# Expert weights laid out by half the rows of a pair of experts instead of by expert

## The diff under test

The pieces keep their size, number and order. A gate or up piece now holds one half of the rows (four of the eight 128-row tiles) of both experts; a down piece holds one half of the columns of both. TensorE waits for each piece where its half begins, and releases it where its half ends. ScalarE's wait for the first half of the down result uses that release instead of a semaphore of its own. The host packs the weights accordingly. A branch that runs only where an expert has over 64 tokens reads the same layout in more transfers.

```
             j, k = divmod(i - ATT_PIECES, PAIR_PIECES)
-            return (w_eg, w_eu, w_ed)[k // 2][l, 2 * j + k % 2]
+            return (w_eg, w_eu, w_ed)[k // 2][l, j, k % 2]
...
                     i = ATT_PIECES + PAIR_PIECES * j + k0
-                    arrived(i)
-                    arrived(i + 1)
-                    w2 = [slot8(i), slot8(i + 1)]
                     for k in range(KT):
+                        part, kp = divmod(k, KT // 2)
+                        if kp == 0:
+                            arrived(i + part)
+                            w2 = home(l, i + part).rearrange("p (a k n) -> p a k n", a=2, n=DE)
                         if b == 0 and k in (0, KT // 2):
                             pe.wait_ge(s["xg_ready"], cum(l, "xg_ready", 2 * j + (2 if k else 1)))
                         for a in range(2):
                             m = mm(ps[a * CAP:(a + 1) * CAP, b, :], xg[:, k, a * CAP:(a + 1) * CAP],
-                                   w2[a][:, k, :], start=(k == 0), stop=(k == KT - 1))
-                            if k == KT - 1:
-                                m.then_inc(piece_used, 1)
+                                   w2[:, a, kp, :], start=(k == 0), stop=(k == KT - 1))
+                        if kp == KT // 2 - 1:
+                            m.then_inc(piece_used, 1)
...
                 i = ATT_PIECES + PAIR_PIECES * j + E_DOWN
-                arrived(i)
-                arrived(i + 1)
-                w2 = [slot(i, D), slot(i + 1, D)]
                 pe.wait_ge(s["actT_ready"], cum(l, "actT_ready", j + 1))
                 for half in range(2):
+                    arrived(i + half)
+                    w2 = home(l, i + half).rearrange("p (a f n) -> p a f n", a=2, n=512)
                     for f in range(FT):
                         for a in range(2):
                             m = mm(ps[a * CAP:(a + 1) * CAP, 5 + half, :], actT[:, f, a * CAP:(a + 1) * CAP],
-                                   w2[a][:, f, half * 512:(half + 1) * 512],
-                                   start=(f == 0), stop=(f == FT - 1))
-                            if f == FT - 1 and half == 1:
-                                m.then_inc(piece_used, 1)
-                    if half == 0:
-                        m.then_inc(s["down_half"], 1)
+                                   w2[:, a, f, :], start=(f == 0), stop=(f == FT - 1))
+                    m.then_inc(piece_used, 1)
...
-                act.wait_ge(s["down_half"], cum(l, "down_half", j + 1))
+                used(act, l, ATT_PIECES + E_DOWN, j)
...
+    def row_halves(a):
+
+        a = A(a).reshape(DEPTH, PAIRS, 2, 2, KT // 2, P, DE)
+        return a.transpose(0, 1, 3, 5, 2, 4, 6).reshape(DEPTH, PAIRS, 2, P, -1)
+
+    def column_halves(a):
+
+        a = A(a).reshape(DEPTH, PAIRS, 2, FT, P, 2, 512)
+        return a.transpose(0, 1, 5, 4, 2, 3, 6).reshape(DEPTH, PAIRS, 2, P, -1)
```

More of the change, by code:

```diff
@@ L179 @@
     th_ready=PAIRS, act_ready=PAIRS, act_turned=PAIRS, actT_ready=PAIRS, pick_turned=PAIRS - STORED,
-    pickT_ready=PAIRS - STORED, down_half=PAIRS, y_act=PAIRS, y_dve=PAIRS, scattered=4 * (PAIRS - STORED),
+    pickT_ready=PAIRS - STORED, y_act=PAIRS, y_dve=PAIRS, scattered=4 * (PAIRS - STORED),
     added=4 * (PAIRS - STORED), weighted=1, dest_ready=1, y_stored=16 * STORED, yg_in0=32, yg_in1=32, yg_added=4,
@@ L346, in build_trunk @@
             xg_ready th_ready act_ready act_turned actT_ready pick_turned pickT_ready y_act y_dve
-            scattered added down_half weighted dest_ready y_stored yg_in0 yg_in1 yg_added
+            scattered added weighted dest_ready y_stored yg_in0 yg_in1 yg_added
             nx_sq nx_half nx_ms nx_rstd nx_xn nx_xn_dve nx_turned nx_hT_dve nx_hT_act
@@ L865, in pe_layer @@
                 with pe.Fori(0, NG * EPG * FT) as q:
-                    pe.wait_ge(over[l]["over_ld"], 48 * q + 48)
+                    pe.wait_ge(over[l]["over_ld"], 80 * q + 80)
                     for b, w in ((0, ow_gate), (1, ow_up)):
@@ L1079, in act_layer @@
             with act.If(act.value_load(most_i[0:1, 0:1], min_val=0, max_val=SEQ) > CAP):
-                with act.Fori(0, NG * EPG) as e:
-                    for f in range(FT):
-                        act.wait_ge(over[l]["over_x"], FT * e + f + 1)
+                with act.Fori(0, PAIRS) as j:
+                    for q in range(2 * FT):
+                        a, f = divmod(q, FT)
+                        act.wait_ge(over[l]["over_x"], 2 * FT * j + q + 1)
                         for dst, w in ((ow_gate, w_eg), (ow_up, w_eu)):
[L1085 to L1088, removed]
+                            for h in range(2):
+                                act.dma_start(dst[:, h * KT // 2:(h + 1) * KT // 2, :],
+                                              w[l, j, h].rearrange("p (a k n) -> p a k n", a=2, n=DE)
+                                              [:, a, :, f * P:(f + 1) * P]).then_inc(over[l]["over_ld"], 16)
+                        act.dma_start(ow_down.rearrange("p (h n) -> p h n", h=2),
+                                      w_ed[l, j].rearrange("h p (a f n) -> p h a f n", a=2, n=512)[:, :, a, f, :]
+                                      ).then_inc(over[l]["over_ld"], 16)
+                        act.wait_ge(over[l]["over_g"], 4 * FT * j + 2 * q + 1)
                         A(o_th, ps[:, 0, 0:SEQ], ACT.Tanh, scale=0.5).then_inc(over[l]["over_t"], 1)
@@ L1731, in columns @@
         return a.reshape(d, r // P, P, n).transpose(0, 2, 1, 3).reshape(d, P, -1)
-    def experts(a):
-        a = A(a)
-        return columns(a.reshape(DEPTH * NE, a.shape[2], a.shape[3])).reshape(DEPTH, NE, P, -1)
+    def row_halves(a):
[4 more added lines that the diff above has]
+        return a.transpose(0, 1, 5, 4, 2, 3, 6).reshape(DEPTH, PAIRS, 2, P, -1)
     def halves(a):
@@ L1760 @@
         "w_out": halves(w_out), "w_cmp_k1": columns(w_cmp_k1), "w_cmp_v1": columns(w_cmp_v1),
-        "w_expert_gate": experts(w_expert_gate), "w_expert_up": experts(w_expert_up),
-        "w_expert_down": experts(w_expert_down),
+        "w_expert_gate": row_halves(w_expert_gate), "w_expert_up": row_halves(w_expert_up),
+        "w_expert_down": column_halves(w_expert_down),
         "w_ple_gate": halves(w_ple_gate), "w_ple_proj": columns(w_ple_proj),
```

## The program it belongs to

```
# D_MODEL 1024, D_EXPERT 512, SEQ 256, 16 experts, DEPTH 2
for g in range(N_GROUPS):
    gate_g = where(gsel == g, local, 0)               # routing weights of the tokens
    sl = slice(4 * g, 4 * (g + 1))
    a = silu(einsum('td,edh->teh', tok, w_gate[sl])) * einsum('td,edh->teh', tok, w_up[sl])
    y = y + einsum('teh,ehd->td', a * gate_g[..., None], w_down[sl])
```

## Where the time went without the edit

| what | value |
|---|---|
| median of 3 runs | 889.7 us (889.48 to 892.03) |
| the profiled execution, its own time | 891.8 us |
| its span in the trace | 889.6 us, mean granted clock 0.984 |
| TensorE (PE) busy | 839.2 us, 94% |
| weight load (PEld) busy | 465.6 us, 52% |
| VectorE, ScalarE, GpSimd busy | 31%, 17%, 3% |
| HBM read, mean over the span | 259.95 MB, 297 GB/s |

### One profiled run, no edit

The page is one execution under the profiler, slowest core; times in us unless marked ns, Lnnn a source line. Parts: engine busy times, 40 slices in busy tenths (PEclk is TensorE's granted clock), DMA queues, the critical chain, the costliest instruction groups (busy, mean ns, idle before and its releaser), DMA issues.

```text
span 889.6 us, 10206 instructions
## 1 busy us (share of the span) xinstructions
PE 839.2 (94%) x4164; PEld 465.6 (52%) x4164; DVE 272.8 (31%) x864; ACT 147.8 (17%) x400; POOL 26.1 (3%) x33
## 2 busy tenths in 40 slices
PE   5999999889999999999999999997999999999996
PEld 4887574454444434434488856645444344424342
DVE  2411482232121233232241118604211123313234
ACT  2010382200000000001211007702000000000010
POOL 2000000000000010000020000000000000100000
PEclk9999999979999999999999999997999999999998
DMA  9895205729999999999335822084699999999701
GB/s 380 347 360 200 103 1 227 271 74 424 429 430 425 428 423 427 427 428 422 111 145 203 339 95 95 13 336 172 262 423 430 427 425 430 423 427 428 328 1 47
DMA packets 21200, 262.09 MB, mean 295 GB/s; under 512 B 3005, under 2 KB 3005, under 8 KB 5536
## 3 DMA queue, kind: packets, MB, share of 16 engines
q1 hardware_dynamic: 18848, 254.72, 69.3%
q10 hardware_dynamic: 1152, 5.24, 1.5%
q0 software_dynamic: 1152, 1.46, 0.5%
HBM read 259.95 MB, written 4.19 MB: 297 GB/s over the span
## 4 chain that ended last, share of the span: by engine, by line
PE 77%; DMA 14%; DVE 4%; issue 3%; ACT 1%; POOL 0%; POOLq 0%; DVEq 0%; ACTq 0%
PE ps L797 19%; PE ps L503 12%; DMA ring<-w_expert_up_dram 10%; PE ps L836 9%; PE ps L699 6%; PE ps L752 6%; PE ps L510 5%; PE ps L903 5%; DMA costs<-w_expert_up_dram 4%; PE ps L761 3%; PE ps L634 2%; PE ps L643 1%; PE ps L884 1%; PE ps L525 1%; PE ps L633 1%
## 5 line engine op out<-in xcount | busy, mean ns | idle before, releaser
L797 PE MATMUL ps<-ring,work 128*64 128x512 f32 x736 | 197.8, 598 | 7.7 <-DMA ring<-w_expert_up_dram 7.7
L797 PEld LDWEIGHTS ps<-ring,work 128*64 128x64 f32 x736 | 65.0, 138 | 107.8 <-issue 107.6
L503 PE MATMUL ps<-hT,ring 128*128 128x256 f32 x464 | 102.9, 384 | 1.2 <-DVE hT L1220 1.2
L503 PEld LDWEIGHTS ps<-hT,ring 128*128 128x128 f32 x464 | 89.1, 193 | 14.5 <-issue 2.4
L836 PE MATMUL ps<-ring,work 128*64 128x512 f32 x288 | 70.9, 595 | 0.0
L752 PEld LDWEIGHTS ps<-work,hT 128*128 128x128 f32 x512 | 64.4, 206 | 12.3 <-issue 12.3
L797 PE MATMUL ps<-costs,work 128*64 128x512 f32 x160 | 70.4, 593 | 0.0
L752 PE MATMUL ps<-work,hT 128*128 128x128 f32 x512 | 68.0, 293 | 0.7 <-DVE work L1463 0.7
L797 PE MATMUL ps<-work 128*64 128x512 f32 x128 | 56.0, 592 | 1.9 <-DMA costs<-w_expert_up_dram 1.9
L699 PE MATMUL ps<-ring,hT 128*128 128x512 f32 x128 | 56.3, 596 | 1.4 <-ACT hT L1013 1.4
L836 PE MATMUL ps<-work 128*64 128x512 f32 x224 | 56.7, 595 | 0.0
(11 more groups left out here) (208 smaller groups left out, 804.8 us busy)
## 6 DMA issues: line engine op xcount, KB each, us to landing
ring<-w_expert_up_dram SPq DMA_DIRECT2D x24, 2048.0 KB, 24.3
ring<-w_expert_gate_dram SPq DMA_DIRECT2D x22, 2048.0 KB, 23.2
ring<-w_expert_down_dram SPq DMA_DIRECT2D x18, 2048.0 KB, 30.0
work<-w_expert_down_dram SPq DMA_DIRECT2D x14, 2048.0 KB, 24.3
ring<-w_in_dram SPq DMA_DIRECT2D x10, 2048.0 KB, 11.8
costs<-w_expert_gate_dram SPq DMA_DIRECT2D x6, 2048.0 KB, 28.9
ring<-w_out_dram SPq DMA_DIRECT2D x4, 2048.0 KB, 8.7
work<-w_expert_gate_dram SPq DMA_DIRECT2D x4, 2048.0 KB, 19.8
```

The source lines that it names most:

```text
L503: m = mm(ps[:, bank, c:c + SEQ], w[:, k, col:col + P], hT[:, k, :], start=(k == 0), stop=(k == KT - 1))
L797: m = mm(ps[a * CAP:(a + 1) * CAP, b, :], xg[:, k, a * CAP:(a + 1) * CAP], w2[a][:, k, :], start=(k == 0), stop=(k == KT - 1))
```

## Forecast, written ahead of the run

In the expert phases TensorE was taken to bound the kernel, waiting behind one saturated weight stream. Removing all 9.6 us of its waits gave 889.7 - 9.6 = 880.1 us, range 877.5 to 884.5.

## Timing with the edit

New time over old: 0.9854, so faster.

| | before | after |
|---|---|---|
| median, us (lowest to highest, 5 runs each) | 889.48 (889.22 to 892.03) | 876.55 (875.83 to 878.42) |
| ratio, 95% interval | | 0.9854 (0.9835 to 0.9873) |
| profiled execution, its own time | 891.8 | 878.0 |
| its span, mean granted clock | 889.6, 0.984 | 875.8, 0.987 |

The kernel became 12.9 us faster, by the medians.

What follows compares the result with a forecast made beforehand.

Steps and rivals of the forecast that it cites:

- the mechanism: Expert phases: first buffer freed and every landing 3.4 us sooner, second piece needed 3.5 us later, so no weight waits remain.
- the term of 9.6 us for the waits: TensorE's waits for up weights, 7.7 + 1.9 us over two layers, all expected to go.
- The slack: Layer 0's last up-weight wait: piece lands at 383.6, needed at 385.9, 2.3 us to spare; layer 1 alike.
- The way in which it could have become slower: Mid-product waits stall TensorE 0.28 us in 32 up and down products, 9.0 us; with old stream timing 898.7 us; slower 0.04.

## Looking back

### Why the prediction came out as it did

**The main cause.** In seven of the eight late pairs of experts TensorE waited for the weights of the up product, which came late in a saturated stream. The change lets that stream start half a product sooner and needs its second piece half a product later. All such waits went, and with them 12.74 us of the two expert stretches (from a layer's first gate product to the end of its last scatter: 221.33 and 222.90 us before, 215.74 and 215.75 after). With the waits taken out of the old kernel by shorter loads the stretches were 215.71 and 215.70 us and the time 876.38 us, against 876.55 us with the change.

**Right: the mechanism.** The prediction said that every landing moves 3.4 us forward. With the earlier release alone the last pair's up weights of layer 0 landed 3.45 us sooner relative to the first gate product. It said that the second piece is needed 3.5 us later: with the later wait alone the stream did not move, and the waits fell from 9.6 to 3.6 us. Either half alone left a part (881.22 and 882.77 us against 888.93). It said that both together cover every wait, and no wait for weights was left.

**Wrong: the term of 9.6 us for the waits.** The step that failed took TensorE's idle time, read off the trace's rows of waits, as the whole cost of waiting: "so all 9.6 us should go", then 889.7 - 9.6 = 880.1. The stretches lost 12.74 us, and the medians 12.9. What stood beside the idle time:

- Restarts. Gate and up take 13.73 us in one run, but 6.89 + 7.09 = 13.98 us when split by a wait. Layer 0 shows it whole: 4.7 us of idle time in four waits, 5.59 us lost, so 0.9 us, or 0.2 us a wait, that no row of waits holds.
- The clock. In layer 1 a wait of 2.1 us was followed by a lower granted clock: 0.57 in the stretch from 792 to 796 us, with 1.00 on both sides of it, so most of these 4 us ran at 1.2 GHz, the lower of the two levels, and not at 2.4. The up product took 8.75 us instead of 7.09. The prediction saw this row and counted nothing for it, as the median might lack it. The new layout with the old waits and releases showed it again (8.78 us, behind a wait of 2.0 us). The Trainium skill, in "TensorE: Matmul & The Clock Gate", section "HAM oscillation — how this bites in real kernels", describes this mechanism: waits for DMA between batches of matmuls let the clock fall to half, and the next batch starts slow. The two traces agree in kind. The waits of its example are of about 3 to 5 us; here waits of 2.0 and 2.1 us were followed by the fall, and the measurement decides.
- A wait that the slow product hid. With either half of the change alone the clock stayed up there, and the last pair of layer 1 waited 0.6 us; before it didn't wait at all, since TensorE was late anyway. So the drop cost less than its 1.7 us. With the earlier release alone layer 1 still lost 218.61 - 215.75 = 2.86 us; with the 3.45 us of the earlier stream that makes 6.3 us that the stream would have cost by itself. With the later wait alone the same sum is 218.51 - 215.75 + 3.45 = 6.2 us. The stretch lost 7.15 us, which leaves some 0.85 us for the clock's net part. That is worked out, not measured by a run of its own.

Together 5.6 + 6.3 + 0.85 = 12.7 us, where the last term is what was left over. The rows of the profiled execution, added up without that detour, give as much: 9.6 us of idle time, seven restarts of 0.22 us (1.6 us) and the 1.7 us of the slow product make 12.9 us, against the 12.74 lost.

**How far this holds for other executions.** The sum above is that of one profiled execution of the kernel before, of 891.8 us, with a mean granted clock of 0.984. Of the 13 runs of that kernel beside the experiments, nine had 0.989 or 0.990 and 886.98 to 889.04 us, median 887.75. An estimate: the drop cost (1.00 - 0.57) x 4 = 1.7 us of clock, 0.002 of the mean, and with the earlier release alone, where there was no drop, the mean was 0.989, and would have been 0.987 with one; so most of these nine probably had no drop. The changed kernel is 11.2 us faster than they are, where 5.6 + 6.3 = 11.9 us would be due without the clock's part. So leaving the clock out of a median can be defended. The 9.6 us were too little even so, for want of the restarts and of the wait that the slow product hid.

**The slack was overstated too,** as TensorE without restarts comes sooner than was reckoned. The prediction gave the last wait of layer 0 2.3 us to spare. In the trace of the changed kernel that piece is issued at 349.4 us and lands 33.9 us later, at 383.3, and the middle of its product starts at 384.7: 1.4 us. In layer 1 it lands at 777.0 + 34.5 = 811.5 us and is needed at 812.3: 0.8 us. The full gain was nearer to its edge than it looked.

**The way in which it could have become slower.** Stalls from waits in the middle of running products did not occur: gate and up take 13.73 us before (where no weights are waited for) and after, and down 7.02 to 7.03 us.

**Open.** The profiled spans differ by 13.8 us, 1.1 us more than the expert stretches: 0.3 us at the start and 0.8 us between the layers. Between the layers the granted clock tells a part of it. Ahead of layer 1's first gate product it stood at its lower level for 10.3 us before and for 7.0 us after, and the gather there took 6.32 and 5.84 us. That time varies between executions of code that the kernels share: ahead of the two first gate products it was 6.9 and 7.0 us with the earlier release alone, 10.4 and 10.4 us with the later wait alone. The old kernel with shorter loads reached its first gate product 2.9 us sooner, in code that it shares. So the change is not claimed as the cause of any of this. No run separates the gate and up part of the edit from its down part, so what the latter adds is open.

### What to carry to other kernels

When a saturated stream feeds a product from two buffers, cut the pieces along the order in which the product reads them: the first buffer then comes free, and the second is needed, half a product apart, at no cost in bytes or instructions. The two shifts add up against one and the same wait, so compare their sum (3.45 us each here) with the delay that the stream imposes (5.6 and 6.3 us a layer). Take that delay from the stretch with waits less the stretch without them, since idle rows alone came out too small here: 9.6 us, where 12.7 were lost in the profiled execution and 11.9 are due without the clock's part.

### What the runs showed of the hardware

- Of TensorE's waits for weights, those of 2.0 and 2.1 us (the new layout with the old waits and releases, and the kernel before) were followed by a lower granted clock; none of 1.9 us or less was, in any profile here. Both were the wait of the same pair, the third late one of layer 1, so its length and its place can't be told apart. Busy time by stretch of the kernel before (us, PE busy, granted clock, DMA share, GB/s), around that wait:

```profile
790.00:792.00 2.00, 0.22 (x2) 1.00 0.98 418
792.00:794.00 2.00, 1.67 (x4) 0.58 1.00 426
794.00:796.00 2.00, 2.00 (x8) 0.57 1.00 426
796.00:800.00 4.00, 4.00 (x20) 1.00 1.01 430
```

- Whether the drop is in every execution isn't shown. The new layout with the old waits and releases had five runs with a mean granted clock of 0.984 and 891.5 to 891.8 us, and five with 0.989 to 0.990 and 887.0 to 889.1 us; the profiled one, with the drop, is of the first kind. But one drop is only 0.002 of the mean (1.7 us of 889). The mean also holds the lower level ahead of each layer's first gate product, which lasted 6.9 to 10.4 us in the profiles here. With the later wait alone the mean was 0.986 with no drop in the expert stretches. Ahead of layer 1's first gate product, the kernel before, then after (same columns):

```profile
611.40:621.70 10.30, 7.21 (x33) 0.50 0.19 80
```

```profile
607.50:614.50 7.00, 6.21 (x28) 0.51 0.02 5
```

- The stream of 2 MB pieces kept 422 to 430 GB/s in the page's slices in the middle of the expert stretches, before and after, also with its start moved into the first gate product.
